# Layer 1's combined feed-forward slices: VectorE's additions of products placed earlier, the first SiLU placed ahead of the last combined activations

### What is the reference?

```python
def swiglu(h, w_gate, w_up, w_down):
    return (jax.nn.silu(h @ w_gate) * (h @ w_up)) @ w_down

h = rmsnorm(x, p["norm_ffn"]) * (1.0 + sc2) + sh2
x = x + g2 * swiglu(h, p["w_gate"], p["w_up"], p["w_down"])   # D_FF = 2816: 22 slices of 128
```

### What does the change do?

On VectorE the addition of the first two products comes right after `gate_up32`, the low part of the previous slice (`gs_lo`) stands between the first and the second addition, and the low part of A22 between the second and the third. In slice `PLAIN` the low part of the last combined activations stands in between instead. On ScalarE the copy of the first product comes earlier in slice `PLAIN`, the last combined activations (`combined(3)`) come after the first SiLU, and a SiLU of one column stands ahead of the modulation.

```diff
@@ -1617,11 +1617,11 @@
                 eng.wait_ge(S["gu32_ready"], ac.next("gu32_ready"))
                 act(gs_hi[:, i, :], gate_up32[:, :], ACT.Copy).then_inc(S["gu_hi"], ac.up("gu_hi"))
 
+            def combined(j):
+                eng.wait_ge(S["t_sum"], ac.next("t_sum", 3))
+                act(t_hi[:, :, j, :], t_sum[:, j % 2, :, :], ACT.Copy).then_inc(S["t_hi"], ac.up("t_hi"))
+
             def modulate_seven(l):
-
-                def combined(j):
-                    eng.wait_ge(S["t_sum"], ac.next("t_sum", 3))
-                    act(t_hi[:, :, j, :], t_sum[:, j % 2, :, :], ACT.Copy).then_inc(S["t_hi"], ac.up("t_hi"))
 
                 for n, k in enumerate(PAIRED):
                     eng.wait_ge(S["normed"], ac.next("normed"))
@@ -1635,10 +1635,10 @@
                     if n in (4, 6):
                         combined((n - 4) // 2)
                 combined(2)
-                combined(3)
 
             def ffn_seven(l):
                 root()
+                act(ada_row[:, 1:2], ones[:, 0:1], ACT.Silu)
                 if l == 0:
                     eng.wait_ge(S["gain_ready"], ac.next("gain_ready"))
                 modulate_seven(l)
@@ -1652,6 +1652,8 @@
                             eng.wait_ge(S[ac.last], ac.ended())
                             eng.sem_inc(S[f"acc_free{r}"], ac.told(f"acc_free{r}"))
                             eng.sem_inc(S["silu_ready"], ac.told("silu_ready"))
+                            if f == 0:
+                                combined(3)
                             tile_of()
                             if f == 0:
                                 gu_high(i)
@@ -1660,10 +1662,11 @@
                             continue
                         if f == PLAIN:
                             block_hi(l, f, A12, 0)
+                            lone_product(tile[0] % 2, i, n)
                             act(h_hi[:, 0:KH, HIGH], t_last[:, :, :], ACT.Copy).then_inc(S["t_hi"], ac.up("t_hi"))
-                            gu_high(i - 1)
                             block_hi(l, f, S4, 0)
                             block_hi(l, f, A22, 0)
+                            gu_high(i - 1)
                         elif i == 0:
                             block_hi(l, f, A12, 0)
                             block_hi(l, f, S4, 0)
@@ -1674,9 +1677,10 @@
                         following = i + 1 < nf
                         if following:
                             block_hi(l, f + 1, A11, n + 1)
-                        lone_product(tile[0] % 2, i, n)
-                        if i and f > PLAIN:
-                            gu_high(i - 1)
+                        if f > PLAIN:
+                            lone_product(tile[0] % 2, i, n)
+                            if i:
+                                gu_high(i - 1)
                         if following:
                             for q in (S2, S1, S3, A12):
                                 block_hi(l, f + 1, q, n + 1)
@@ -2394,14 +2398,17 @@
                 ins = tt(gs_lo[:, i, :], gate_up32[:, :], gs_hi[:, i, :].bitcast(f32), ALU.subtract)
                 ins.then_inc(S["gu_ready"], v.up("gu_ready"))
 
-            def combine_first(i, n):
+            def combine_first(i, n, between, after):
+
                 banks, _ = seven_banks(i, tile[0] % 2)
                 eng.wait_ge(S["prod"], 7 * n + 2)
                 eng.wait_ge(S["silu2"], 3 * n + 1)
                 tt(both, lone, banks[1], ALU.add).then_inc(S["post"], v.up("post"))
+                between()
                 eng.wait_ge(S["prod"], 7 * n + 3)
                 eng.wait_ge(S["post"], v.made["post"])
                 tt(quad[:, 3, :], both, banks[2], ALU.add).then_inc(S["post"], v.up("post"))
+                after()
                 eng.wait_ge(S["prod"], 7 * n + 4)
                 eng.wait_ge(S["post"], v.made["post"])
                 tt(quad[:, 3, :], quad[:, 3, :], banks[3], ALU.add).then_inc(S["post"], v.up("post"))
@@ -2417,6 +2424,11 @@
                 eng.wait_ge(S["post"], v.made["post"])
                 eng.wait_ge(S["gu_ready"], v.made["gu_ready"])
                 gu_made()
+
+            def last_low():
+                eng.wait_ge(S["t_hi"], v.next("t_hi"))
+                ins = tt(h_lo[:, 0:KH, HIGH], t_last[:, :, :], h_hi[:, 0:KH, HIGH].bitcast(f32), ALU.subtract)
+                ins.then_inc(S["t_lo"], v.up("t_lo"))
 
             def ffn_seven(l):
                 rms(D, split_lo)
@@ -2440,25 +2452,18 @@
                             continue
                         if f == PLAIN:
                             block_lo(l, f, A12)
-                            eng.wait_ge(S["t_hi"], v.next("t_hi"))
-                            ins = tt(h_lo[:, 0:KH, HIGH], t_last[:, :, :], h_hi[:, 0:KH, HIGH].bitcast(f32), ALU.subtract)
-                            ins.then_inc(S["t_lo"], v.up("t_lo"))
+                            combine_first(i, n, last_low, lambda: block_lo(l, f, A22))
                             gu_low(i - 1)
-                            block_lo(l, f, A22)
                         elif i == 0:
                             block_lo(l, f, A12)
                             block_lo(l, f, A22)
+                            combine_first(i, n, lambda: None, lambda: None)
                         else:
                             combine_last(i - 1, n - 1)
-                            block_lo(l, f, A22)
                             seven_gu(n - 1)
-                        following = i + 1 < nf
-                        if following:
+                            combine_first(i, n, lambda: gu_low(i - 1), lambda: block_lo(l, f, A22))
+                        if i + 1 < nf:
                             block_lo(l, f + 1, A11)
-                        if i and f > PLAIN:
-                            gu_low(i - 1)
-                        combine_first(i, n)
-                        if following:
                             block_lo(l, f + 1, A12)
                         else:
                             split_lo()
```

### What did one profiled run look like?

The page is one execution under the profiler, slowest core; times in us unless marked ns, Lnnn a source line. Parts: engine busy times, 40 slices in busy tenths (PEclk is TensorE's granted clock), DMA queues, the critical chain, the costliest instruction groups (busy, mean ns, idle before and its releaser), DMA issues.

```text
span 2010.1 us, 31741 instructions
## 1 busy us (share of the span) xinstructions
PE 1896.7 (94%) x12704; PEld 1788.6 (89%) x12704; DVE 1301.8 (65%) x1981; ACT 639.6 (32%) x901; POOL 304.2 (15%) x256
## 2 busy tenths in 40 slices
PE   6999978989999999999999999999996999999998
PEld 4998757889999999998799799799796999999998
DVE  5977657787847756766565565565567466575666
ACT  2325633232212212223332332332335334243342
POOL 0001010000000000000000010010004376393750
PEclk8999989989999999999999999999998999999999
DMA  8521044315334543323122122122111132222221
GB/s 286 165 66 42 2 147 132 98 50 167 126 105 126 164 129 101 115 85 108 53 83 85 53 83 85 53 83 85 53 53 42 36 91 74 83 77 91 76 69 69
DMA packets 213677, 185.46 MB, mean 92 GB/s; under 512 B 10993, under 2 KB 198833, under 8 KB 213553
## 3 DMA queue, kind: packets, MB, share of 16 engines
q1 hardware_dynamic: 209632, 172.27, 27.6%
q0 software_dynamic: 3616, 11.29, 1.7%
q10 hardware_dynamic: 305, 0.10, 0.0%
HBM read 176.42 MB, written 7.21 MB: 91 GB/s over the span
## 4 chain that ended last, share of the span: by engine, by line
PE 80%; DVE 14%; ACT 2%; issue 2%; DMA 1%; POOL 0%; DVEq 0%; SPq 0%; ACTq 0%; POOLq 0%
PE acc L668 49%; PE acc L1206 4%; PE mix L1121 4%; PE acc L1121 4%; PE acc L1237 2%; PE acc L1253 2%; DVE w_lo L2384 2%; PE acc L705 1%; DVE gs_lo L2394 1%; PE mix L1226 1%; DVE gate_up L2389 1%; PE mix L752 1%; PE mix L884 1%; PE mix L1206 1%; DVE tbuf L1992 1%
## 5 line engine op out<-in xcount | busy, mean ns | idle before, releaser
L668 PE MATMUL acc<-h_hi,w_hi 128*128 128x320 f32 x1504 | 350.0, 314 | 21.4 <-ACTq L1653 8.6
L668 PE MATMUL acc<-h_lo,w_hi 128*128 128x320 f32 x1504 | 346.6, 312 | 3.3 <-DVE h_lo L1942 2.1
L668 PE MATMUL acc<-h_hi,w_lo 128*128 128x320 f32 x1504 | 345.5, 311 | 0.0
L1315 ACT ACTIVATE w_hi<-raw 128x2048 fp32r<-128x2048 f32 x96 | 183.5, 1913 | 473.3 <-PE acc L668 451.9
L1856 DVE TENSOR_TENSOR w_lo<-raw,w_hi 128x2048 fp32r<-128x2048 f32 x96 | 220.0, 2291 | 148.0 <-ACT w_hi L1315 145.0
L668 PEld LDWEIGHTS acc<-h_hi,w_hi 128*128 128x128 f32 x1504 | 252.9, 190 | 26.4 <-issue 23.1
L668 PEld LDWEIGHTS acc<-h_lo,w_hi 128*128 128x128 f32 x1504 | 253.5, 190 | 6.0 <-DVE h_lo L1942 4.2
L668 PEld LDWEIGHTS acc<-h_hi,w_lo 128*128 128x128 f32 x1504 | 254.4, 190 | 0.0
L1966 DVE SCALAR_TENSOR_TENSOR xT<-acc,mod,xT 128x128 f32<-128x128 f32 (+2 forms) x312 | 117.9, 433 | 134.2 <-PE acc L668 131.2
L1992 DVE SCALAR_TENSOR_TENSOR tbuf<-ada_raw,scond,tbuf 128x256 f32<-128x256 f32 x392 | 172.7, 482 | 7.0
L2757 POOL TENSOR_TENSOR w_lo<-s_sum,w_hi 128x512 fp32r<-128x512 f32 x80 | 112.3, 1426 | 49.7 <-ACT w_hi L1600 49.6
(11 more groups left out here) (447 smaller groups left out, 4107.4 us busy)
## 6 DMA issues: line engine op xcount, KB each, us to landing
ada_raw<-in_l_w_ada_dram SPq DMA_DIRECT2D x68, 512.0 KB, 4.7
raw<-in_l_w_in_dram SPq DMA_DIRECT2D x64, 512.0 KB, 4.4
raw<-in_l_w_gate_dram SPq DMA_DIRECT2D x44, 512.0 KB, 4.0
raw<-in_l_w_up_dram SPq DMA_DIRECT2D x44, 512.0 KB, 5.2
raw<-in_l_w_out_dram SPq DMA_DIRECT2D x24, 512.0 KB, 4.5
raw<-in_l_w_down_dram SPq DMA_DIRECT2D x32, 384.0 KB, 3.7
raw<-in_l_w_ada_dram SPq DMA_DIRECT2D x18, 512.0 KB, 4.6
raw<-in_l_w_down_dram SPq DMA_DIRECT2D x16, 512.0 KB, 6.3
```

The costliest lines, as they stand in the source:

```text
L668: last = mm(acc[:, 2 * r + b, 0:HALF], w[:, k * cols + col:k * cols + col + P], x[:, k, b * HALF:(b + 1) * HALF], start=(k == 0 and n == 0 ...
L1315: act(w_hi[s][:, :], raw[s][:, :], ACT.Copy).then_inc(S[f"w_hi{s}"], ac.up(f"w_hi{s}"))
```

### What were the times without the change?

| what | before |
|---|---|
| median of 3 runs | 2012.81 us (2007.88 to 2016.53) |
| the profiled execution, its own time | 2011.71 us |
| its span in the profile | 2010.1 us |
| mean granted TensorE clock | 0.974 of full speed |
| TensorE busy | 1896.7 us, 94% |
| VectorE busy | 1301.8 us, 65% |
| ScalarE busy | 639.6 us, 32% |
| GpSimd busy | 304.2 us, 15% |

### What did the forecast say?

TensorE was taken to bound layer 1's combined slices, with one hole per slice waiting for VectorE. Terms 16.9 + 6.8 + 2 + 1.5 = 27 us took 2012.8 to 1986 us, 8 in 10 between 1979 and 1996.

### Did it help?

Run time went down by 1.5%.

The changed kernel takes 1985.24 us (median of 4 runs, 1975.49 to 1986.09) against 2013.95 us (2007.88 to 2016.53) for the kernel before on the same chip: ratio 0.9851, 95% interval 0.9812 to 0.9889. The profiled execution took 1984.63 us, its span is 1983.1 us, and its mean granted clock 0.977 (0.974 before).

What follows compares the result with a forecast made beforehand.

Steps and rivals of the forecast that it cites:

- all 13 waits for the first addition go: Layer 1's combined slices: with VectorE's addition right after `gate_up32`, TensorE no longer waits for it; all 13 waits, 16.9 us, vanish.
- this is worth 16.9 us: Combined slices: the gain expected from ending TensorE's 13 listed waits for VectorE's first addition, 9.7 + 7.2 = 16.9 us.
- the first SiLU's earlier place brings 6.8 us: Ahead of slice 1: TensorE's single 8.6 us wait shrinks, letting it go on at about 1546.9 instead of 1553.71; 6.8 us.
- 2 us come back in slice 1, and 1.5 in slices 2 and 3: Matmuls slowed after waits recover: 2 of 2.8 us behind the SiLU wait, about 1.5 after the first slice's wait.
- GpSimd does not become the bound: Combined slices: the strongest way to slower, eight GpSimd instructions taking 15.0 us per slice, 2020 us, was not expected; slower 0.02.
- the weaker way, later reloads of the weights: Combined slices: A22's low part coming later delays weight reloads, eating only some of the gain; no size or own chance given.

### Why was the prediction right?

The main cause of the outcome is the place of VectorE's first addition. In a combined slice TensorE makes seven products and may add the fifth to its bank only once VectorE has added the first two. Before the change that addition stood behind five pieces of VectorE's work, so it came 1.3 to 1.6 us late in four of the six slices of each full chunk, 12 in all, and about 2.3 late in slice 2. With the slices' part of the change alone the kernel took 1992.6 us against 2014.6, 22 us less; with the first SiLU's part alone 2002.9 us, 11.7 less; with both, 1985.2 against 2014.0, 28.7 less. The forecast was 1986 us. Not run alone was the earlier copy of the first product on ScalarE in slice 2, so its share of that slice's gain is open.

**That all 13 waits for the first addition go.** They did: the waits of 9.7 and 7.2 us for this addition are not among the waits after, and a slice takes 12.31 us. Moving one instruction of VectorE (`gs_lo`, the low part of the previous slice, 1.9 us) behind the addition and nothing else ended 12 of the 13 and took a full chunk from 80.1 to 74.1 us, 17.7 us over the three (20.4 in the medians); moving all of it gave 73.9. VectorE was not short of time, it did things in the wrong order.

**That this is worth 16.9 us: too small.** The three full chunks alone went from 80.07 to 73.88 us each, 18.6 us, where 14.8 of the 16.9 are listed for their 12 waits, and slice 2's wait was worth about 1.7 more. That is 20.3 us, 3.4 above the term. The list counts a wait from the modelled end of the last matmul, but a matmul of 0.31 us is followed by the next 0.147 us after it starts. Before the change (timeline of TensorE, one of the longest of these waits):

```profile
1661.90 0.31 PE L1121 MATMUL acc<-t_lo,w_hi 128*128 128x320 f32 x1
1663.61 0.38 PE L1121 MATMUL acc<-h_hi,w_hi 128*128 128x320 f32 x1 [1.40 <-DVE h L2401]
1663.83 0.30 PE L1121 MATMUL acc<-h_hi,w_lo 128*128 128x320 f32 x1
```

From start to start that is 1.71 us, less 0.147, so 1.56 lost where 1.40 is listed; and the matmul after it starts 0.22 us later instead of 0.147, another 0.07. So each of the 12 waits cost 0.23 us more than is listed: 14.8 + 12 x 0.23 = 17.6. The first slice of each chunk held a short wait at the same place that is not listed at all, 0.26 us: with these it is 18.4 of the 18.6 measured. The Trainium skill, "TensorE: Matmul & The Clock Gate" (section "Single matmul latency"), puts a single warm bf16 matmul of N columns at (398 + N)/2.4 ns; with N = 320 that estimate is 0.30 us. The rows here are of fp32r and their ends are modelled: they give 0.31, which agrees but is not a measurement. The spacing of 0.147 is what a stream pays.

**That the first SiLU's earlier place brings 6.8 us.** From the first normed tile of this part to slice 1's first matmul it took 28.3 us before and 21.4 after, 6.9 less, and the other pair of banks was freed in time, as slice 1's 96 matmuls run without a wait. With this part alone it was 21.4 too. Most of it is the order of the last combined activations and the SiLU; without the early table load TensorE's wait was 3.1 us instead of 1.6, in one execution.

**That 2 us come back in slice 1, and 1.5 in slices 2 and 3, from faster matmuls.** Slice 1 went from 16.86 to 14.31 us, 2.55, as the granted clock went from 0.83 to 1.00, that is from a mix of 1.2 and 2.4 GHz to 2.4 throughout. Two kernels that kept the wait of 8.6 us ahead of it took 16.1 and 16.2 us, so in their executions 1.8 were to be won. Slices 2 and 3 went from 28.51 to 25.30 us: about 1.7 of it the wait of 2.1 us less a new one of 0.3, the other 1.5 the clock, 0.94 before. In that execution the clock stood at 1.00 until the wait and at 0.60 from 1580 to 1584 us, right after it. But two kernels that still had the 2.1 us wait, with only the SiLU or only `gs_lo` moved, held a clock of 1.00 there and took 27.0 us. So the 1.5 us were lost in one execution of three, and that they were there to be won in the pair of traces compared here is luck.

**That GpSimd does not become the bound.** It was the strongest way to a slower kernel: eight instructions of 1.88 us are 15.0 us per slice, and 2020 us in all. In the second chunk GpSimd's instructions took 1.55 us on average (63.4 us for 41), and TensorE waited for GpSimd once in all, 0.3 us, in slices 2 and 3. But it came near. GpSimd worked through this chunk all but without a pause, five rounds of eight from 1623.03 to 1686.10 us, 12.6 each, while TensorE needs 12.31 for a slice. In the second slice of the chunk the low part that TensorE needs first was ready 3.9 us ahead of its use, and in the slices behind it 3.5, 2.7, 2.3 and 1.9 (timeline of GpSimd in the changed kernel; the start of the round for the sixth slice and the first low part of it; TensorE begins this slice at 1681.88 and its second product, which needs that part, at 1683.64):

```profile
1673.51 1.29 POOL L2772 TENSOR_TENSOR s_sum<-raw 128x512 f32<-128x512 f32 x1
...
1680.02 1.74 POOL L2762 TENSOR_TENSOR w_lo<-s_sum,w_hi 128x512 fp32r<-128x512 f32 x1
```

The chunk ended before the lead was used up, and the down projection gave GpSimd 42 us to win it back. Of the weaker way, later reloads of the weights, nothing is seen: no wait of TensorE for a transfer is listed in this part.

The terms sum to 31 us in the trace against the forecast's 27; the span shrank by 27 only, because the first normed tile came 4.2 us later in that execution, in code that did not change. The medians differ by 28.7. So the median came out nearer to 1986 than the terms alone would have brought it: the term for the 13 waits was 3.4 us too small, and the work ahead of this part took longer by as much. Whether that is chance is not shown, as the tile came at 1525.4 to 1526.7 us in the three kernels without the slices' part and at 1528.7 to 1531.4 in the three with it. A lasting loss of that size is unlikely: with the slices' part alone the medians fell by 22.0 us, and the trace gives 22.2 from the first normed tile on.

### What carries over to other kernels?

Where one engine waits for a small result of another that is not full, look at what stands ahead of that result in program order, and move one piece longer than the lateness behind it; here taking one instruction of 1.9 us out of the way ended 12 of 13 waits, though four others still stood there. Such a wait is in the chain as a stretch of the other engine's steps, though its busy share is 69% there (55.3 of 80.07 us). For a pipelined engine count the loss of a wait from start to start, less the usual spacing, and not from the end of the last instruction. And when a bound is taken away, look how far the next engine is from being it: here GpSimd needs 12.6 us a slice where TensorE now needs 12.3, and only its lead hides that.

### What did the runs show of the hardware?

- VectorE's operations on two operands in SBUF took up to 2.3 times as long beside GpSimd's. In the kernel before, `gate_up` took 0.82 or 0.83 us in the 8 cases in which GpSimd did nothing and 1.91 to 1.93 in the 12 in which it worked throughout; additions with an operand in a bank of PSUM took 0.47 to 0.49 (128x320) either way. The low parts of the weights took 0.69 alone and 0.74 to 1.79 beside it, so the price is not a fixed one. The Trainium skill, "GPSIMD Engine Reference" (section "Specifications"), says that GpSimd contends for SBUF with VectorE instructions that have two SBUF inputs; the traces agree. This lengthened the work ahead of the first addition, but it did not have to end for the waits to go: with `gs_lo` alone moved, `gate_up` still took 1.92.
- The table load took 1.28 us, with the SiLU starting 0.02 us after its end. The Trainium skill, "ScalarE: Activation LUTs" (section "What ACT_TABLE_LOAD costs"), gives about 1283 ns for it, which agrees, and about 2.66 us with a drain; here TensorE's wait grew by 1.5 us only (3.1 against 1.6), which is near the load alone and not 2.66, and the measurement decides.
- After a wait of 1.6 us the granted clock stayed at 1.00 (slice 1 in 14.31 and 14.34 us); after one of 3.1 us it was 0.89 (15.85 us), after 8.6 us 0.83 to 0.88 (16.12, 16.16 and 16.86 us). Over slices 2 and 3, which held the 2.1 us wait, it was 0.94 once (0.60 in the 4 us behind the wait) and 1.00 twice.
